# V gathered as four slots of 32 tokens, summed in four strips of PE; dots and V spread over all stages of a streaming encoder step

## The chip, the cores and the metric

One Trainium2 chip; the program runs on 1 core. The metric is the time of one execution on the device in microseconds (us), median of the runs. Everything is float32.

## The reference

One step of a hybrid encoder, one layer: RMSNorm, one input projection, two mixers (attention with forget gates, and a gated recurrence in chunks, HGRN2), an output projection, a residual; then RMSNorm and PEER, a retrieval of single-neuron experts; a final RMSNorm. There are 512 prompt tokens, 16 meta tokens and 64 sample tokens of width 1024. The part that the change touches is PEER:

```python
def block(xb):                      # tokens x 1024
    q = (xb @ w_query).reshape(T, PEER_HEADS, 2, PEER_HALF)
    s = jnp.einsum('thcd,hcnd->thcn', q, sub_keys)
    sa, ia = lax.top_k(s[:, :, 0], PEER_TOPK)
    sb, ib = lax.top_k(s[:, :, 1], PEER_TOPK)
    ...
    top_s, top_j = lax.top_k(cand, PEER_TOPK)
    eidx = jnp.take_along_axis(cidx, top_j, axis=-1)
    gate = jax.nn.softmax(top_s.astype(jnp.float32), axis=-1).astype(xb.dtype)
    act = jax.nn.gelu(jnp.einsum('thkd,td->thk', expert_u[eidx], xb), approximate=False)
    return jnp.einsum('thk,thkd->td', gate * act, expert_v[eidx])
```

With 8 heads and 16 experts a head, each token reads 128 rows of U and 128 rows of V, 4 KB each, from two tables of 16384 rows in HBM.

## The kernel before

**Tiles and stages.** Tokens go in five tiles of 128 partitions. Tile 0 holds the 64 sample tokens and the 16 meta tokens (its PEER part only the 64 sample tokens, folded: 64 columns with two experts side by side in the partitions); tiles 1 to 4 hold the prompt. A loop over t = 0 to 4 runs one stage a tile: attention, head by head; the recurrence (places "levels", "masks", "gram1", "gram2", "norm"); "out" and "rows" (output projection, norm, query projection); then top-k, which ends with the indices (`chosen`, L1540). Stage 0 holds the projections of all tiles too.

**Gathers.** For each of 576 columns (64 of tile 0, 128 of each other tile) GpSimd's queue (POOL) gathers one row of U for each of the 128 tokens (512 KB), and later one row of V. DVE multiplies the U tile with h2 and sums each row (a dot, `dot`, L1311). After all dots of a tile ACT applies gelu, DVE multiplies with the gates (`weights`, L1329). For V, ACT scales an identity by the weights (L729, a diagonal of 128 x 128) and PE adds diagonal times V into PSUM (`weighted`, L949): two matmuls with 512 columns each a gather, which the trace counts as four records since each float32 matmul makes two.

**Order.** Everything is written out by hand. `PLACES` says how many dots and V's are done at each place of a stage: in stage t the dots of tile t-1 from "start" to "rows" (none in top-k), the V's of tile t-2 from "start" to "rows" and V's of tile t-1 in "top". POOL walks the same list, U and V in turn, and waits before each gather for a free place of a ring (`u_free`, `v_free`): 5 places for U, 4 for V, so U and V share one queue in order. PE runs the V's of a place between its other work (scores, turned probabilities and so on), and frees each V's place by itself. DVE runs the dots of a place after the place's own work (in a head after the scores' mask and maximum).

**The end.** Of the V columns 288 are early (`EARLY`: 64, 96, 96, 32 of tiles 0 to 3). The other 288, and the 128 dots of tile 4, come in a loop behind stage 4 (L571, L862, L1193, L1580): in each group of 16 columns PE sums 10 and DVE sums 6 by weighted additions (L1580); DVE adds PE's sum (L1592), and `finish` (L1547) normalizes tile by tile. Early sums are kept in HBM (`y_dram`).

Of the kernel before, what the change touches and what calls it, by code (L numbers as in the profile page):

```python
# [28 lines left out]
P = 128  # L29
D = 1024  # L30
# [33 lines left out]
RING_U, RING_V, RING_L = 5, 4, 4  # L64

EARLY = [64, 96, 96, 32]
PARTS = len(EARLY)

DVE_SLOTS = [1, 4, 7, 9, 12, 15]
PE_SLOTS = [j for j in range(GROUP) if j not in DVE_SLOTS]  # L70
ND, NPE = len(DVE_SLOTS), len(PE_SLOTS)
WO_RING = 5

KEYS_FROM = 2
# [10 lines left out]
FIRST_TOP = 27  # L85
# [20 lines left out]
def build(nc, x_prompt, x_sample, cache_kt, cache_v, cache_logf, state_hgrn, meta_tokens, w_in,  # L106
# [4 lines left out]
    with ExitStack() as ctx:  # L111
# [3 lines left out]
        def sem(name):  # L115
# [20 lines left out]
        y_part = spare[:, RING_L:RING_L + PARTS, :]  # L136
        ring_p = arena[:, 0:NPE * D].rearrange("p (r n) -> p r n", r=NPE)
        ring_d = arena[:, NPE * D:(NPE + ND) * D].rearrange("p (r n) -> p r n", r=ND)
# [16 lines left out]
        diag_v = sb("diag_v", [P, RING_V * P])  # L155
# [10 lines left out]
        k_pr = sb("k_pr", [P, HEADS * PROMPT_KEYS])  # L166
        k_prompt = k_pr[:, :].rearrange("p (h k) -> p h k", h=HEADS)
# [59 lines left out]
        b_in, u_free, p_free, d_free, gelu_done, wgt_done, diag_done = (sem(n) for n in (  # L227
            "b_in", "u_free", "p_free", "d_free", "gelu_done", "wgt_done", "diag_done"))
        masks_in, masks_ready, h2_copied, h2_doubled, wo_used = (sem(n) for n in (
            "masks_in", "masks_ready", "h2_copied", "h2_doubled", "wo_used"))  # L230
        y_even_added, y_odd_added = sem("y_even_added"), sem("y_odd_added")
# [14 lines left out]
        p_in = [sem(f"p_in{i}") for i in range(NPE)]  # L246
        d_in = [sem(f"d_in{i}") for i in range(ND)]
# [78 lines left out]
        def early_columns(t):  # L326
            cols = columns_of(t)
            return cols[0:EARLY[t]] if 0 <= t < PARTS else range(0)

# [4 lines left out]

        plan, dots_taken, values_taken = {}, 0, 0
        for t in range(TILES):
            for place, n_dots, n_values in PLACES:
                cols = columns_of(t - 1) if t else range(0)  # L340
                n_dots = min((n_dots * len(cols)) // SLOTS, len(cols) - dots_taken)
                of_dots = list(cols[dots_taken:dots_taken + n_dots])
                dots_taken = 0 if place == "top" else dots_taken + n_dots
                tile = t - 1 if place == "top" else t - 2
                early = early_columns(tile)
                n_values = min((n_values * min(len(early), 96)) // 96, len(early) - values_taken)
                if place == "top" and t == 1:
                    n_values = min(FIRST_TOP, len(early))
                if place == "rows" or place == "top" and t == TILES - 1:
                    n_values = len(early) - values_taken  # L350
                of_values = list(early[values_taken:values_taken + n_values])
                values_taken = 0 if place == "rows" else values_taken + n_values
                plan[t, place] = (of_dots, of_values, tile)

        value_order = [k for key in plan for k in plan[key][1]]
        value_rank = {k: i for i, k in enumerate(value_order)}

        def late_groups(t):

            return T_GROUPS - len(early_columns(t)) // GROUP  # L360


        late = [(t, S_GROUPS + T_GROUPS * t - late_groups(t)) for t in range(1, TILES)]
        late_total = sum(late_groups(t) for t in range(1, TILES))
# [1302 lines left out]
```

## Time and profile before

| what | us |
|---|---|
| median of 3 runs | 2475.39 |
| lowest, highest run | 2458.23, 2478.68 |
| span of the profiled execution, first to last instruction | 2471.6 |

For the profiled execution the span is given and no time around it; the median of the runs is 3.8 us above this span. The profile's page lists busy time per engine (PE matmul, PEld weight load, DVE, ACT, POOL), a span cut in slices, the chain of work that ended last, and groups of instructions. The granted clock of PE is given as a share of its full 2.4 GHz. A POOL gather instruction counts as busy while it writes its descriptors, not while data moves.

### The profile page before, as it was taken

The page shows a single profiled execution, that of the slowest core. Times are in us where ns is not written, and L with a number is a line of the kernel's source. Part 1 is how long each engine was busy: PE and PEld are TensorE (multiplying, and loading weights), DVE is VectorE, ACT ScalarE, POOL GpSimd, SP SyncE. Part 2 cuts the span into 40 slices and gives each one's busy share as a digit, 9 for nine tenths or more (in the row PEclk, how much of TensorE's full clock was granted, in tenths as well). Part 3 has the DMA queues.
Part 4 walks back from the last instruction along what each step waited for, and adds up shares of the span by engine and source line. Part 5 has one row for each costly group of instructions (what it writes and reads, how often), then busy time and mean ns, then how long its engine had stood idle before and what let it go on. Part 6 is the DMA issues. An engine that isn't in the chain of part 4 may idle for free.

```text
span 2471.6 us, 16009 instructions
## 1 busy us (share of the span) xinstructions
PE 1772.0 (72%) x4768; PEld 800.5 (32%) x4768; DVE 1439.0 (58%) x2873; ACT 393.7 (16%) x873; POOL 1385.1 (56%) x1197
## 2 busy tenths in 40 slices
PE   5899967346865766876777886777797556566886
PEld 2444433133422422323332433332342112222332
DVE  3335230785777756846765667665582666656544
ACT  2122211111211210211211221211121110000210
POOL 3012100344577667468756557756746577777775
PEclk8789988557986889987889997888999788878899
DMA  9211343457789899789989879889979899999997
GB/s 304 76 52 52 136 152 143 155 207 254 269 278 338 286 341 332 253 291 324 332 336 376 283 262 359 313 326 343 336 246 372 318 357 378 376 361 411 409 382 303
DMA packets 198074, 705.84 MB, mean 286 GB/s; under 512 B 22400, under 2 KB 24656, under 8 KB 195824
## 3 DMA queue, kind: packets, MB, share of 16 engines
q0 software_dynamic: 171552, 629.78, 69.6%
q1 hardware_dynamic: 26448, 75.18, 8.5%
q8 instruction: 34, 0.56, 0.1%
q14 instruction: 40, 0.33, 0.0%
HBM read 688.40 MB, written 16.19 MB: 285 GB/s over the span
## 4 chain that ended last, share of the span: by engine, by line
POOL 26%; PE 23%; DMA 20%; issue 9%; DVE 9%; ACT 3%; DVEq 0%; ACTq 0%; POOLq 0%
POOL arena L505 26%; DMA arena<-peer_expert_v,idx_all 11%; PE PD L949 10%; DMA arena<-peer_expert_u,idx_all 7%; PE PD L884 4%; DVE arena L1311 2%; PE PB L1147 2%; DMA lev<-w_out 2%; PE PC L949 1%; DVE w L1432 1%; PE PC L1045 1%; PE PB L1169 1%; PE PA L1185 1%; ACT L647 1%; DVE w L1430 1%
## 5 line engine op out<-in xcount | busy, mean ns | idle before, releaser
L1311 DVE SCALAR_TENSOR_TENSOR arena<-arena,h 128x1024 f32<-128x1024 f32 x576 | 699.0, 1223 | 381.1 <-DMA arena<-peer_expert_u,idx_all 378.0
L505 POOL DMA_INDIRECT arena<-peer_expert_u,idx_all x576 | 683.4, 1186 | 397.2 <-issue 164.0
L505 POOL DMA_INDIRECT arena<-peer_expert_v,idx_all x576 | 644.5, 1119 | 352.8 <-PE PD L949 213.9
L949 PE MATMUL PD<-arena,diag_v 128*128 128x512 f32 x1152 | 612.7, 680 | 225.8 <-ACT diag_v L729 129.8
L949 PEld LDWEIGHTS PD<-arena,diag_v 128*128 128x128 f32 x1152 | 233.4, 215 | 571.0 <-issue 306.8
L949 PE MATMUL PC<-arena,act 128*128 128x512 f32 x360 | 202.1, 710 | 119.0 <-DMA arena<-peer_expert_v,idx_all 80.2
L949 PE MATMUL PD<-arena,act 128*128 128x512 f32 x360 | 199.2, 698 | 81.2 <-DMA arena<-peer_expert_v,idx_all 79.5
L1580 DVE SCALAR_TENSOR_TENSOR lev<-arena,dots_all,lev 128x1024 f32<-128x1024 f32 x108 | 138.7, 1285 | 131.1 <-DMA arena<-peer_expert_v,idx_all 104.8
L884 PE MATMUL PD<-arena 128*128 128x512 f32 x384 | 174.3, 608 | 0.0
L729 ACT ACTIVATE diag_v<-consts,dots_all 128x128 f32<-128x128 f32 x288 | 107.3, 396 | 319.9 <-PE PD L949 306.6
L949 PEld LDWEIGHTS PC<-arena,act 128*128 128x128 f32 x360 | 75.5, 223 | 245.5 <-issue 190.2
L949 PEld LDWEIGHTS PD<-arena,act 128*128 128x128 f32 x360 | 72.2, 215 | 207.9 <-issue 201.7
L884 PEld LDWEIGHTS PD<-arena 128*128 128x128 f32 x384 | 72.7, 194 | 85.3 <-issue 84.3
L872 ACT ACTIVATE act<-consts,dots_all 128x128 f32<-128x128 f32 x180 | 54.1, 387 | 258.0 <-PE PD L949 132.4
L1147 PE MATMUL PB<-lev,rows_t 128*128 128x512 f32 x160 | 84.8, 685 | 12.6 <-DMA lev<-w_out 6.9
L1169 PE MATMUL PB<-arena,rows_t 128*128 128x512 f32 (+1 forms) x160 | 73.9, 622 | 5.6 <-ACT rows_t L819 5.6
L756 ACT ACTIVATE w<-PA,small 64x576 f32<-64x576 f32 (+5 forms) x48 | 25.3, 528 | 321.5 <-DVE small L1367 318.8
L646 ACT ACTIVATE small<-small 128x1 f32<-128x1 f32 (+1 forms) x17 | 3.5, 204 | 421.1 <-DVE small L1225 421.1
L1169 PE MATMUL PC<-arena,rows_t 128*128 128x512 f32 (+1 forms) x160 | 69.5, 592 | 0.0
L539 POOL TENSOR_TENSOR diag_v<-diag_v,small 128x32 f32<-128x32 f32 x1 | 0.2, 246 | 113.6 <-ACT diag_v L690 113.6
L1045 PE MATMUL PC<-v_pr,w 128*128 128x64 f32 (+2 forms) x240 | 44.2, 312 | 24.5 <-ACT w L774 24.5
L1364 DVE TENSOR_TENSOR PA<-PA,consts 128x128 f32<-128x128 f32 (+4 forms) x56 | 13.9, 249 | 74.0 <-PE PA L1026 73.8
(260 smaller groups left out, 1679.9 us busy)
## 6 DMA issues: line engine op xcount, KB each, us to landing
lev<-w_out SPq DMA_DIRECT2D x40, 512.0 KB, 7.8
arena<-w_in SPq DMA_DIRECT2D x8, 2048.0 KB, 14.5
arena<-peer_expert_u,idx_all POOLq DMA_INDIRECT x576, 6.1
arena<-peer_expert_v,idx_all POOLq DMA_INDIRECT x576, 6.2
arena<-w_in POOLq DMA_DIRECT2D x4, 2048.0 KB, 8.6
arena<-peer_w_query POOLq DMA_DIRECT2D x8, 1024.0 KB, 8.2
act<-staged SPq DMA_DIRECT2D x4, 1796.0 KB, 7.2
staged<-arena POOLq DMA_DIRECT2D x7, 1024.0 KB, 11.5
```

The costliest lines, as they stand in the source:

```text
L505: pool.indirect_dma_start(slot, None, table[0], bass.IndirectOffsetOnAxis(ap=idx_all[:, k:k + 1], axis=0)).then_inc(arrived, 16)
L647: eng.activation(rstd[:, 0:n], rstd[:, 0:n], ACT.Exp, scale=-0.5).then_inc(root_ready, 1)
L729: eng.activation(diag_v[:, (n % RING_V) * P:(n % RING_V + 1) * P], base, ACT.Copy, scale=dots_all[:, k:k + 1]).then_inc(vdiag_done, 1)
L756: eng.activation(w1[0:m, D * (a % 2):D * (a % 2) + n], score_psum(a, n)[0:m, :], ACT.Exp, bias=negmax[0:m, h:h + 1], accum_out=psums[0:m, ...
L872: eng.activation(act[:, place:place + P], ident, ACT.Copy, scale=dots_all[:, bass.ds(at, 1)]).then_inc(diag_done, 1)
L884: last = pe.matmul(out, x[:, c * P:(c + 1) * P], weights[:, c, :], start=(c == 0), stop=(c == DC - 1))
L949: ins = pe.matmul(psum[:, half * 512:(half + 1) * 512], diag, value[:, half * 512:(half + 1) * 512], start=first, stop=last)
L1045: last = pe.matmul(PC[0:m, h * HD:(h + 1) * HD], w2[0:k, at:at + m], value_rows(t, q0, i, k, h // (HEADS // KV_HEADS)), start=(i == 0), st ...
L1147: last = pe.matmul(PB[:, half * 512:(half + 1) * 512], rows_t[:, c * P:(c + 1) * P], w_out_sb[:, slot, half * 512:(half + 1) * 512], start ...
L1169: last = pe.matmul(psum[0:nq, half * 512:half * 512 + 512], rows_t[:, c * P:c * P + nq], w_query_sb[:, c, first:first + 512], start=(c == ...
L1311: eng.scalar_tensor_tensor(out=slot, in0=slot, scalar=1.0, in1=h2[:, :], op0=ALU.mult, op1=ALU.mult, accum_out=out).then_inc(free, 1)
L1580: eng.scalar_tensor_tensor(out=x1, in0=ring_d[:, i, :], scalar=dots_all[:, bass.ds(at, 1)], in1=x1, op0=ALU.mult, op1=ALU.add).then_inc(d_ ...
```

## The change

1. **V by slots.** A gather of V now brings, for one strip of 32 tokens, four experts of each: partition 32 q + i holds expert slot q of token i. A tile's 128 gathers stay 128, with a table of indices of its own (`idx_v`, copied in 16 blocks of 32 x 32 on DVE) and weights moved the same way (`strip_weights`, 16 block copies on ACT). The weights of a gather become a 128 x 32 matrix, so that one matmul adds the four slots and gives 32 output rows; gathers for strips 0 to 3 follow one another.
2. **Quads.** PE takes four gathers at once (`weighted_quad`): it waits for all four landings and four matrices, then runs, for each half of 512 columns, one matmul a strip: 8 matmuls. Each place is freed by its strip's matmul of the second half. The early V ring keeps 4 places.
3. **Places.** Stage 1 has the 64 dots of tile 0 and no V; stage 2 128 dots and all 64 V of tile 0; stages 3 and 4 128 dots and all 128 V of tiles 1 and 2. 20 of 128 dots stand in ten steps of top-k (16 before the new indices), and V stand also behind each half of the query projection. Weights, gelu and the copy of h2 move behind top-k.
4. **End.** The V of tiles 3 and 4 (256) and the dots of tile 4 come behind stage 4, written out, all V on PE, none on DVE; 12 V of tile 3 are issued as soon as the weights' space is free, 16 are kept for the end of the dots. The V ring there has 12 places (16 on two engines before), the U ring 8 (4 before). `finish` runs once for tiles 0 to 2 and once for tiles 3 and 4.

The diff, cut to what orders the work:

```diff
-RING_U, RING_V, RING_L = 5, 4, 4
-EARLY = [64, 96, 96, 32]
-DVE_SLOTS = [1, 4, 7, 9, 12, 15]
+RING_U, RING_V = 5, 4
+RING_L, RING_P = 8, 12
+RING_D = 8
+STRIP, QUAD = 32, 4
+TABLES = 3
+PARTS = TILES - 2
+LEFT = 16
-PLACES = [("start", 9, 4)] + [(f"head{h}", 6, 2) for h in range(HEADS)] + [
-    ("levels", 4, 8), ("masks", 8, 3), ("gram1", 0, 2), ("gram2", 0, 2),
-    ("norm", 6, 6), ("out", 11, 0), ("rows", SLOTS, 14), ("top", 0, 34)]
+DOT_PLACES = [("start", 9)] + [(f"head{h}", 5) for h in range(HEADS)] + [
+    ("levels", 4), ("masks", 6), ("gram1", 3), ("gram2", 3), ("norm", 5), ("out", 8), ("rows", 30)] + [
+    (f"top{i}", 2) for i in range(TOP_STEPS)]
+VALUE_PLACES = [("start", 2)] + [(f"head{h}", 1) for h in range(HEADS)] + [
+    ("levels", 2), ("masks", 1), ("gram1", 1), ("gram2", 1), ("norm", 2), ("rows", 2), ("pq0", 3), ("pq1", 3), ("top", 7)]
+GATHER_PLACES = [("start",)] + [(f"head{h}",) for h in range(HEADS)] + [
+    ("levels",), ("masks",), ("gram1",), ("gram2",), ("norm", "out"), ("rows", "pq0", "pq1"),
+    tuple(f"top{i}" for i in range(TOP_STEPS)) + ("top",)]
...
+            for t in range(1, TILES):
+                pool.wait_ge(chosen, t)
+                for places in GATHER_PLACES:
+                    of_keys = [k for place in places for k in dots_at.get((t, place), ())]
+                    of_values = [n for place in places for n in values_at.get((t, place), ())]
+                    n_values = 0
+                    for i in range(max(1, len(of_keys))):
+                        if of_keys:
                             k = of_keys[i]
+                            pool.wait_ge(u_free, k + 1)
+                            gather_u(k, ring_u[:, k % RING_U, :], u_in[k % RING_U])
+                        until = len(of_values) * (i + 1) // max(1, len(of_keys))
+                        for n in of_values[n_values:until]:
+                            pool.wait_ge(v_free, n + 1)
+                            gather_v(*early_of(n), ring_v[:, n % RING_V, :], v_in[n % RING_V])
+                        n_values = until
...
+            pool.wait_ge(pq_done, 2 * TILES)
+            for n in range(RING_P):
+                gather_late(n)
+            pool.wait_ge(chosen, TILES)
...
+            for m, k in enumerate(columns_of(TILES - 1)):
+                if m >= RING_L:
+                    pool.wait_ge(l_free, m - RING_L + 1)
+                gather_u(k, ring_l[:, m % RING_L, :], l_in[m % RING_L])
+                until = RING_P + (SLOTS - LEFT - RING_P) * (m + 1) // SLOTS
+                for n in range(taken, until):
+                    gather_late(n)
+                taken = until
+            for n in range(taken, 2 * SLOTS):
+                gather_late(n)
...
-            def weighted(psum, diag, value, first, last):
+            def weighted_quad(psum, t, n, ring, slot, at, free):
+                strips = strips_of(t)
                 for half in range(2):
-                    ins = pe.matmul(psum[:, half * 512:(half + 1) * 512], diag,
-                                    value[:, half * 512:(half + 1) * 512], start=first, stop=last)
-                return ins
+                    for i in range(QUAD):
+                        c = (n + i) % strips
+                        ins = pe.matmul(psum[c * STRIP:(c + 1) * STRIP, half * 512:(half + 1) * 512],
+                                        diag_v[:, (at + i) % RING_D * STRIP:((at + i) % RING_D + 1) * STRIP],
+                                        ring[:, slot + i, half * 512:(half + 1) * 512],
+                                        start=(n + i < strips), stop=(n + i >= strips * (STRIP - 1)))
+                        if half:
+                            ins.then_inc(free, 1)
 
             def early_values(t, place):
...
+                    for slot in range(QUAD):
+                        pe.wait_ge(v_in[(n + slot) % RING_V], 16 * ((n + slot) // RING_V + 1))
+                    pe.wait_ge(vdiag_done, n + QUAD)
+                    weighted_quad(PD, tile, i, ring_v, n % RING_V, n, v_free)
...
+                    early_values(t, f"pq{n}")
...
                     for i in range(n):
                         last = eng.max(val[:, i, 0:8], values[i])
                     link(last)
+                    some_dots(t, f"top{step}")
...
+                for row, col, to_row, to_col in blocks_of(t):
+                    at = t % TABLES * SLOTS + to_col
+                    eng.tensor_copy(idx_v[to_row:to_row + STRIP, at:at + STRIP], e_part[0][row:row + STRIP, col:col + STRIP])
                 eng.tensor_copy(idx_all[:, first:first + n], e_part[0][:, 0:n]).then_inc(chosen, 1)
```

## Rows read from the trace of the kernel before

**Rows 1.** The page's first part: busy time, share and instructions per engine.
```profile
PE 1772.0 (72%) x4768; PEld 800.5 (32%) x4768; DVE 1439.0 (58%) x2873; ACT 393.7 (16%) x873; POOL 1385.1 (56%) x1197
```

**Rows 2.** Stretches: us; busy (count) PE, PEld, DVE, ACT, POOL; clock; DMA; GB/s.
```profile
467.00:696.00 229.00, 141.86 (x438) 78.64 (x439) 172.16 (x434) 40.69 (x84) 117.34 (x91) 0.76 0.71 247
696.00:1054.00 358.00, 236.59 (x656) 113.21 (x655) 252.54 (x563) 55.68 (x123) 234.91 (x194) 0.81 0.87 308
1054.00:1453.00 399.00, 303.10 (x815) 138.55 (x813) 253.57 (x562) 70.22 (x156) 265.09 (x225) 0.88 0.88 319
1453.00:1850.00 397.00, 302.47 (x849) 141.60 (x850) 255.75 (x569) 71.53 (x155) 262.77 (x224) 0.88 0.88 317
1850.00:2472.00 622.00, 410.12 (x741) 151.12 (x739) 336.61 (x430) 73.65 (x207) 447.77 (x418) 0.86 0.95 366
```

**Rows 3.** The line that writes the indices (five times): min/median/max ns, starts.
```profile
L1540 DVE CAST idx_all<-lev x5: 194/226/227, 467.2 to 1849.7; 128x128 int32<-128x128 f32 x4, 128x64 int32<-128x64 f32 x1
```

**Rows 4.** The chain that ended last, by engine.
```profile
POOL 26%; PE 23%; DMA 20%; issue 9%; DVE 9%; ACT 3%; DVEq 0%; ACTq 0%; POOLq 0%
```

**Rows 5.** The timeline, attention of stage 3: start us, us, engine, line.
```profile
1095.33 1.22 DVE L1311 SCALAR_TENSOR_TENSOR arena<-arena,h 128x1024 f32<-128x1024 f32 x1
...
1095.51 1.85 POOL L505 DMA_INDIRECT arena<-peer_expert_u,idx_all  x1 [0.30 <-issue]
...
1097.66 0.94 POOL L505 DMA_INDIRECT arena<-peer_expert_u,idx_all  x1 [0.30 <-issue]
```

**Rows 6.** Stretches: attention of stage 3, its top-k, the tail twice (columns: rows 2).
```profile
1100.00:1190.00 90.00, 55.56 (x147) 26.73 (x146) 57.70 (x105) 12.53 (x42) 72.78 (x57) 0.77 0.93 332
1403.00:1453.00 50.00, 46.63 (x104) 18.14 (x102) 49.01 (x191) 10.04 (x25) 26.68 (x26) 1.00 0.81 277
2009.00:2277.00 268.00, 158.71 (x241) 54.68 (x240) 171.43 (x242) 20.93 (x64) 206.38 (x193) 0.80 0.98 376
2330.00:2450.00 120.00, 105.20 (x230) 41.00 (x228) 49.28 (x39) 16.43 (x51) 93.57 (x86) 1.00 0.99 378
```

**Rows 7.** The chain in order of time, top-k of stage 3: start us, us, what.
```profile
1402.53 5.53 DMA arena<-peer_expert_v,idx_all
...
1408.10 3.71 PE PD L949 x8
...
1417.47 2.00 PE PD L949 x4
1419.46 0.26 issue
...
1441.67 5.84 DMA arena<-peer_expert_v,idx_all
...
1454.41 4.97 DMA arena<-peer_expert_v,idx_all
```

**Rows 8.** The chain in order of time, from the last gather to the last scaling.
```profile
2453.79 6.34 DMA arena<-peer_expert_v,idx_all
...
2461.86 1.23 DVE lev L1592
...
2467.30 1.28 DVE lev L1557
```

**Rows 9.** Who waited for whom: us in total, times, longest.
```profile
POOL arena L505 <- PE PD L949: 213.9, 154, 13.4
```

**Rows 10.** PE's timeline, attention of stage 3: the matmuls of two V.
```profile
1148.27 5.50 PE L949 MATMUL PD<-arena,diag_v 128*128 128x512 f32 x8 [5.49 <-ACT diag_v L729]
```

**Rows 11.** The chain in order of time, attention of stage 3: one V.
```profile
1187.05 3.75 PE PD L949 x4
```

**Rows 12.** Groups by line: xcount, busy us, mean ns of one, idle before.
```profile
L1311 DVE SCALAR_TENSOR_TENSOR arena<-arena,h 128x1024 f32<-128x1024 f32 x576 | 699.0, 1223 | 381.1 <-DMA arena<-peer_expert_u,idx_all 378.0
...
L1580 DVE SCALAR_TENSOR_TENSOR lev<-arena,dots_all,lev 128x1024 f32<-128x1024 f32 x108 | 138.7, 1285 | 131.1 <-DMA arena<-peer_expert_v,idx_all 104.8 <-DMA lev<-x_dram 17.6 <-DVE lev L1592 3.5
```

**Rows 13.** Groups by line and form: the query product, 128 and 64 columns of weights.
```profile
L1169 PE MATMUL PB<-arena,rows_t 128*128 128x512 f32 x128 | 58.2, 614 | 4.5 <-ACT rows_t L819 4.5
...
L1169 PE MATMUL PB<-arena,rows_t 128*64 128x512 f32 x32 | 15.7, 654 | 1.1 <-ACT rows_t L819 1.1
```

More of the change, by code:

```diff
@@ new lines, in value_column, with blocks_of @@
+        def value_column(t, n):
+            strips = strips_of(t)
+            return n % strips, n % strips * STRIP + n // strips
+        def blocks_of(t):
+            for c in range(strips_of(t)):
+                for q in range(P // STRIP):
+                    row, col = (c * STRIP, q * STRIP) if t else (q // 2 * N_SAMPLE + c * STRIP, q % 2 * STRIP)
+                    yield row, col, q * STRIP, c * STRIP
+        dots_at, values_at = {}, {}
+        for t in range(TILES):
+            cols, taken = columns_of(t - 1) if t else range(0), 0
+            for place, n in DOT_PLACES:
+                n = min(n * len(cols) // SLOTS, len(cols) - taken)
+                if place == DOT_PLACES[-1][0]:
+                    n = len(cols) - taken
+                dots_at[t, place] = cols[taken:taken + n]
+                taken += n
+            first, count = (0, 0) if t < 2 else (0, SLOTS // 2) if t == 2 else (SLOTS // 2 + SLOTS * (t - 3), SLOTS)
+            taken = quads_taken = 0
+            for place, quads in VALUE_PLACES:
+                quads_taken += quads
+                until = count // QUAD * quads_taken // (SLOTS // QUAD) * QUAD
+                values_at[t, place] = range(first + taken, first + until)
+                taken = until
+            assert taken == count
@@ L1497, in sixteen @@
                         eng.sem_inc(read, 1)
+                    some_dots(t, f"top{step + 1}")
                     for i in range(n):
@@ L1500, in sixteen @@
                     link(last)
+                    some_dots(t, f"top{step + 2}")
                     for i in range(n):
@@ L1503, in sixteen @@
                     link(last)
-                if t:
-                    weights(t - 1)
-                sixteen(scores, [tk_left[:, i, :] for i in range(2 * ph)], tk_val, tk_idx, ps_read)
+                    some_dots(t, f"top{step + 3}")
+                sixteen(scores, [tk_left[:, i, :] for i in range(2 * ph)], tk_val, tk_idx, 0, ps_read)
                 pairs = TOPK * TOPK
@@ new lines, in _, with finish @@
+                some_dots(t, "top9")
+                if t:
+                    eng.wait_ge(top_done, t + 1)
+                    weights(t - 1)
+            eng.wait_ge(h2_copied, TILES)
+            for m, k in enumerate(columns_of(TILES - 1)):
+                eng.wait_ge(l_in[m % RING_L], 16 * (m // RING_L + 1))
+                dot(ring_l[:, m % RING_L, :], dots_all[:, k:k + 1], l_free)
+            weights(TILES - 1)
+            def finish(t0, t1):
+                for t in range(t0, t1):
+                    x1 = x1_all[:, t * D:(t + 1) * D]
+                    y = y_part[:, t, :] if t < PARTS else (PC, PA)[t - PARTS][:, :]
+                    link(eng.tensor_tensor(x1, x1, y, ALU.add))
+                    link(eng.tensor_tensor_reduce(rows_t[:, :], x1, x1, 1.0, 0.0, ALU.mult, ALU.add, ss[:, t - t0:t - t0 + 1]))
+                inverse_root(t1 - t0, D)
+                for t in range(t0, t1):
+                    x1 = x1_all[:, t * D:(t + 1) * D]
+                    eng.scalar_tensor_tensor(out=x1, in0=x1, scalar=rstd[:, t - t0:t - t0 + 1], in1=rows[:, :],
+                                             op0=ALU.mult, op1=ALU.mult).then_inc(y_ready, 1)
```

307 lines of the change are left out of this document (108 added, 199 removed).

## The prediction

> **What bounds the kernel now.** I read first the busy shares [rows 1] and the table of stretches cut at the five ends of top-k [rows 2, 3]. No engine is full: PE is busy 72% of the span, POOL 56%, DVE 58%. The stretches show the shape: 467 us before the first index exists, then stages 1 to 4 of 229, 358, 399 and 397 us (the cuts are rounded to the microsecond), then 622 us of tail. POOL's count in each stretch is the number of gathers issued in it, to within two: 91, 194, 225, 224, 418, together the 1152 of the kernel. The DMA engines are busy 0.87 or 0.88 of stages 2 to 4 and 0.95 of the tail. So the gathers, 512 KB each, are what the time after 467 us is made of: 1.77 us a gather in stages 3 and 4 (399/225), 1.49 in the tail (622/418). The chain that ended last agrees: POOL 26%, DMA 20%, PE 23% [rows 4].
>
> What one gather costs is in four rows. POOL alone: 0.94 us and 0.30 us of issue, so one per 1.24 us; a gather that begins under a dot of DVE takes 1.85 us, because it ends only after the dot (1095.33 to 1096.55) has [rows 5]. When the DMA engines are 0.98 busy: 193 gathers in 268 us, 1.39 us each; the stretch without dots gives the same, 86 in 120 us [rows 6]. In the attention of stage 3: 57 in 90 us, 1.58 each. From issue to landing: 4.97 to 5.84 us in top-k, where few are in flight [rows 7], 6.34 for the last of all [rows 8].
>
> **What becomes of the gathers.** The change moves them: 64, 192, 256 and 256 in stages 1 to 4, 384 behind (12 of them need no new index). The tail loses 34, stages 3 and 4 gain 31 and 32. That alone would be good. But the early V ring keeps 4 places, and they now hold one quad: PE waits for all four landings, and the next quad's V can be issued only when PE has freed a place. Before, each place was freed by itself, after its own four matmul records, while the other three were in flight; POOL stood behind PE for 213.9 us in all [rows 9]. After, two quads never overlap. POOL takes its list in order, so the U behind a blocked V wait too, and the U ring of 5 doesn't help. I therefore cost a quad as one round trip:
>
> - From the issue of its first V to that of its last there are, in the code's order, 4 to 8 issue steps, since U stand between (6 in the heads and in "rows"); over the 32 quads of a full stage 182 steps. A step costs 1.24 us (POOL alone) to 1.58 us (attention). I take 1.4: the rate of full DMA engines is 1.39, and there are fewer dots per us than in the attention now.
> - Last V to landing: 4.97 to 6.34; I take 5.5, as in the top-k rows, since the queue drains in each wait.
> - PE until it frees the first place. If the four strips run side by side, a quad is two matmul times, as one V was before: four records, 2.00 us at the full clock of 2.4 GHz [rows 7], 3.75 at half of it [rows 11]. Which clock: in top-k the granted clock is 1.00 and eight records take 3.71 us; in the attention it is 0.77 [rows 6], and eight take 5.50, behind 5.49 us of idle PE [rows 10]. A quad will stand behind some 10 us of idle PE, so I take 3.7.
> - Issue and semaphores: 0.26 [rows 7] and a little, 0.3.
>
> A round trip: 5.5 + 3.7 + 0.3 = 9.5 us beside its steps. A full stage: 182 x 1.4 + 32 x 9.5 = 255 + 304 = 559 us. The one or two U that are issued between two quads lie inside the wait. In two places PE is away when a quad lands: over mix and w_out (from the norm quads to those of "rows"), and over h2 with the first query product; and the last norm quad now stands behind U whose ring places are freed by the "out" dots, which come after mix. I put 5 to 35 us on these together, for no row shows them, and take 20. **Stages 3 and 4: 580 us each**, 2.27 us a gather.
>
> Stage 2 has 192 gathers, 16 quads, and 7 U between most of the quads of the heads (7 x 1.4 = 9.8, as long as the round trip). There the wait is covered, in "rows" and top-k it isn't: four rounds of 8 steps (21 us each) and four of 6 (18 us), 156 us for 82 gathers. The other 110 at 1.77 are 195, and half of the gaps above 10: **360 us**, as now; 335 to 400.
>
> Stage 1 has only U and is bound by its own chain: **229 us**, as now. Of the 64 dots 7 leave "rows", 8 stand in top-k before the indices. Within 8 us either way.
>
> **The other parts.** Dots in top-k: 16 of the 20 stand before the new indices, 16 x 1.23 [rows 12] = 20 us on DVE, which is full there (49.01 of 50 us [rows 6]); seven quads of some 18 us each need longer than the 50 us plus these 20, so they hide it; without that cover it would cost stages 3 and 4 20 us each. The block copies of the indices, 16 of about 0.2 us (a cast of 128 columns takes 0.227 [rows 3]), add 3.6 us a stage on DVE, hidden the same way; those of the weights lie on ACT, busy for 70 of the 399 us of stage 3 [rows 2]. Narrow diagonals save ACT time that nobody waits for. The loads of y_part and of x1 stay ahead of the last V. The tail's 108 weighted sums on DVE (138.7 us [rows 12]) and its 18 additions go: off the path, as the DMA engines are 0.95 busy there.
>
> **Tail.** From the last early V on, 384 gathers at 1.39 = 534 us; the wait of that last quad (9.5 us) lies under the 12 prefetched V (15 us). With 16 V of tile 3 kept back, gelu and the new diagonals of tile 4 have 22 us of cover. The V ring of 12 holds three quads: a quad's 4 steps, landing and PE, 5.6 + 6.3 + 3.7 = 15.6 us, lies inside 12 gathers (16.7). The end: landing 6.3, PE 3.7, two additions, two squares, a root, two scalings and a store, some 15 us by the last rows (one of each takes 2461.86 to 2468.58 there, with its root [rows 8]): 25 us, 7 more than now.
>
> **Sum.** 467 + 229 + 360 + 580 + 580 - 9.5 + 534 + 25 = 2765.5 us against the span of 2471.6. The runs' median lies 3.8 us above that span, which I carry: **2770 us**, 12% slower.
>
> **A rule of the Trainium skill.** Of strips beside each other no row speaks: the narrow matmul of the trace, 64 columns of weights on 512, is no shorter, 654 ns against 614 [rows 13], and it stands alone on its strip. By the Trainium skill ("TensorE: Matmul & The Clock Gate", Part 3: Packing small matmuls) matmuls on different column groups run at once, three of them 2.38 times as fast, starting some 4 ns apart; by that the quad is about two matmul times, as in the forecast. Against it stands "TensorEngine Tiling (Array Packing)", Key Properties, also of the Trainium skill: a change of tiling mode drains the engine, and each quad would change it twice. Neither says how the two passes of a float32 matmul, which the trace counts as two records, are interleaved. No run here shows it. This leads to the first rival.
>
> **Rivals.**
> 1. The strips run one after the other. Then the first place is free after five of eight matmuls. Four take 5.50 us in the attention [rows 10], so five 6.9 instead of 3.7: +3.2 us x 32 = +102 us in each of stages 3 and 4, +25 in stage 2, and the 144 V alone in the tail cost 1.72 instead of 1.39 (+48): 3047. Half beside each other: about 2880. For: no row shows strips together; against: their outputs don't overlap.
> 2. The round trip is short: landing 5.0, full clock (2.0), steps of 1.24. A stage is 182 x 1.24 + 32 x 7.3 = 459, 470 with the gaps; stage 2 340, tail gathers 500: 467 + 229 + 340 + 940 - 7 + 500 + 25 = 2494 and 4: about 2500, within a hair of now. For: top-k shows each of these ends; against: not together with idle PE.
> 3. The other side: the ring doesn't decide, and the gathers go at the pace of the DMA engines, because PE is freed of three quarters of its V time. A gather takes 0.98 x 1.39 = 1.36 us of them; of stage 4's 0.88 x 397 = 349 us, 224 gathers explain 305, so 44 belong to other loads [rows 2, 6]. Stages 3 and 4 then take (256 x 1.36 + 44)/0.98 = 400 us each, stage 2 311: 467 + 229 + 311 + 800 + 534 + 25 = 2366 and 4: 2370. So even this gains in stage 2 and the tail alone. It decides from a round trip (with its steps) of 12 us instead of 17.5. For: DMA is 0.88 busy now, PE for 303 of stage 3's 399 us [rows 2]; against: every landing in the trace takes 4.97 us or more, and steps, landing and PE follow one another by the code.
>
> **Numbers.** The forecast 0.50, rival 1 0.24, rival 2 0.14, rival 3 0.12. The forecast alone spans 2620 to 2880. The range that holds 8 in 10 takes in rival 2 and most of what lies between the forecast and rival 1: 2490 to 2990. A run of this kernel can tell 1% from no change. Faster by over 1%: 0.12 (rival 3); within 1%: 0.07 (the lower half of rival 2); slower: 0.81.
>
> **What would show it.** In stages 3 and 4 POOL should wait on PE's V matmuls some 4 to 5 us per quad (32 times a stage), DMA share fall from 0.88 to about 0.67 ((256 x 1.36 + 44)/580), the granted clock fall below 0.8, and the ends of top-k move from 1453 and 1850 to about 1620 and 2190. The tail should shrink to about 560 us. V quads of 8 matmuls that take 2 to 4 us say side by side, 7 to 13 one after the other. A stage 3 of under 440 us would prove the round trip wrong.

## The result, and the profile after

The changed kernel takes 2877.4 us (median of 4 runs, 2874.1 to 2882.1) against 2475.0 us before: a ratio of 1.163, with a 95% interval of 1.158 to 1.169. The forecast was 2770 us, so the direction was right and the size short by 107 us. The profiled execution spans 2872.0 us.

No engine came nearer to being full. The busy shares of the changed kernel, against [rows 1]:

```profile
PE 1294.1 (45%) x5200; PEld 529.4 (18%) x5200; DVE 1288.3 (45%) x2805; ACT 371.5 (13%) x1038; POOL 1282.5 (45%) x1197
```

PE lost 478 us of work, as the four strips promise, and its idle time grew by 878 us. Where, the stretches between the ends of top-k say (columns as in [rows 2]; the index line starts at 466.1, 699.8, 1145.9, 1740.2 and 2339.5):

```profile
466.00:700.00 234.00, 113.21 (x418) 65.53 (x416) 164.81 (x435) 27.41 (x54) 79.34 (x61) 0.65 0.51 174
700.00:1146.00 446.00, 165.44 (x596) 71.73 (x596) 256.15 (x585) 48.73 (x130) 232.26 (x195) 0.66 0.70 249
1146.00:1740.00 594.00, 212.18 (x936) 83.17 (x936) 255.25 (x576) 67.22 (x203) 268.25 (x256) 0.64 0.68 239
1740.00:2340.00 600.00, 223.66 (x976) 92.36 (x976) 258.73 (x589) 69.14 (x203) 274.41 (x257) 0.62 0.67 237
2340.00:2872.00 532.00, 212.08 (x1040) 41.88 (x1040) 183.51 (x299) 78.10 (x301) 371.07 (x384) 0.61 0.99 395
```

Against the kernel before, stages 2 to 4 are 88, 196 and 202 us longer, stage 1 is 5 longer, and the tail is 89 us shorter. In stages 3 and 4 POOL's work barely grew, while the DMA share fell from 0.88 to 0.68: the engines that move the rows are waiting to be asked. Whom POOL waits for, in the whole kernel:

```profile
POOL arena L520 <- PE PD L982: 561.3, 71, 19.8
POOL arena L514 <- DVE arena L1338: 238.4, 40, 20.2
```

The first row answers to the 213.9 us of [rows 9]. In stages 3 and 4 alone it is 487.9 us in 62 waits, 7.6 us for each of the 64 quads; the wait for DVE is 7.5 us there, and nearly all the rest of the second row lies in stages 1 and 2. One round trip of a quad in the attention of stage 3, from the chain in order of time (start us, us, what):

```profile
1300.35 0.94 POOL arena L520
...
1305.38 0.94 POOL arena L520
1306.32 0.31 issue
1306.63 0.94 POOL arena L514
1307.57 0.30 issue
1307.87 6.36 DMA arena<-peer_expert_v,idx_v
1314.23 0.24 issue
1314.47 3.73 PE PD L982 x16
1318.20 0.13 issue
1318.33 0.94 POOL arena L520
```

Between two quads there are 18.0 us (1300.35 to 1318.33): 7.5 of issue steps, 6.36 from the issue of the last V until it has landed, 3.73 on PE. No V of another quad moves meanwhile. The next round in the chain takes 18.9 us.

### The profile page after: what moved, and what is told of

Same layout as the page of the kernel before. It is cut to its first block, busy times and chain, and to the rows that moved or that the text cites. A ratio compares the mean times of both kernels' runs of the same rounds, so it can differ in the third digit from the quotient of the medians.

```text
span 2872.0 us, 16209 instructions
## 1 busy us (share of the span) xinstructions
PE 1294.1 (45%) x5200; PEld 529.4 (18%) x5200; DVE 1288.3 (45%) x2805; ACT 371.5 (13%) x1038; POOL 1282.5 (45%) x1197
## 4 chain that ended last, share of the span: by engine, by line
PE 25%; POOL 24%; DMA 23%; issue 9%; DVE 8%; ACT 2%; DVEq 0%; POOLq 0%; SPq 0%; ACTq 0%
DMA arena<-peer_expert_v,idx_v 20%; POOL arena L520 12%; POOL arena L514 12%; PE PD L982 11%; PE PD L914 3%; PE PB L1204 3%; PE PC L1204 2%; DVE arena L1338 2%; DMA arena<-peer_expert_u,idx_all 2%; DMA lev<-w_out 1%; PE PB L1182 1%; PE PA L982 1%; DVE w L1459 1%; PE PC L1080 1%; PE PC L982 0%
## 5 line engine op out<-in xcount | busy, mean ns | idle before, releaser
L520 POOL DMA_INDIRECT arena<-peer_expert_v,idx_v x576 | 575.5, 999 | 748.9 <-PE PD L982 561.3
L514 POOL DMA_INDIRECT arena<-peer_expert_u,idx_all x576 | 649.8, 1128 | 498.3 <-DVE arena L1338 238.4
L982 PE MATMUL PD<-arena,diag_v 128*32 128x512 f32 x1280 | 312.2, 987 | 1041.6 <-DMA arena<-peer_expert_v,idx_v 1020.5
L982 PEld LDWEIGHTS PD<-arena,diag_v 128*32 128x32 f32 x1280 | 64.3, 154 | 1236.8 <-issue 1236.8
L751 ACT ACTIVATE diag_v<-consts,gate_all 128x32 f32<-128x32 f32 x576 | 135.2, 309 | 638.1 <-PE PC L982 278.4
L982 PE MATMUL PC<-arena,diag_v 128*32 128x512 f32 x512 | 110.2, 1008 | 230.8 <-DMA arena<-peer_expert_v,idx_v 223.1
L982 PE MATMUL PA<-arena,diag_v 128*32 128x512 f32 x512 | 98.5, 906 | 70.7 <-DMA arena<-peer_expert_v,idx_v 70.7
L982 PEld LDWEIGHTS PC<-arena,diag_v 128*32 128x32 f32 x512 | 21.4, 154 | 320.3 <-issue 320.3
L1080 PEld LDWEIGHTS PC<-v_pr,w 128*128 128x128 f32 (+2 forms) x240 | 41.5, 240 | 61.0 <-issue 31.3
L1338 DVE DVE_READ_ACCUMULATOR arena<-arena,h 128x1 f32 x576 | 47.6, 83 | 0.0
```

The lines of the kernel that those rows point to most:

```text
L514: pool.indirect_dma_start(slot, None, peer_expert_u[0], bass.IndirectOffsetOnAxis(ap=idx_all[:, k:k + 1], axis=0)).then_inc(arrived, 16)
L520: pool.indirect_dma_start(slot, None, peer_expert_v[0], bass.IndirectOffsetOnAxis(ap=idx_v[:, k:k + 1], axis=0)).then_inc(arrived, 16)
L751: return eng.activation(diag_v[:, at * STRIP:(at + 1) * STRIP], consts[:, C_FOLD:C_FOLD + STRIP], ACT.Copy, scale=gate_all[:, k:k + 1])
L982: ins = pe.matmul(psum[c * STRIP:(c + 1) * STRIP, half * 512:(half + 1) * 512], diag_v[:, (at + i) % RING_D * STRIP:((at + i) % RING_D + 1 ...
L1080: last = pe.matmul(PC[0:m, h * HD:(h + 1) * HD], w2[0:k, at:at + m], value_rows(t, q0, i, k, h // (HEADS // KV_HEADS)), start=(i == 0), st ...
L1338: eng.scalar_tensor_tensor(out=slot, in0=slot, scalar=1.0, in1=h2[:, :], op0=ALU.mult, op1=ALU.mult, accum_out=out).then_inc(free, 1)
```

## The experiments

The theory (A): the four places of the early V ring hold exactly one quad, so the round trip of a quad (its issue steps, the landing, PE) can't overlap the next one's, and this sets stages 2 to 4. Rivals: (B) PE's time for the sums sets them; (C) the new places of the dots, DVE and the U ring do. In every run below the tail keeps its quads, unless said otherwise. The stages of all runs but the last three, which change the tail alone, in us, read from the starts of the index line, with one profile each (the last column is the time of the run; a median only for the first two rows and the last):

| kernel | first index | stage 1 | 2 | 3 | 4 | tail | time |
|---|---|---|---|---|---|---|---|
| before | 467 | 229 | 358 | 399 | 397 | 622 | 2475.0 |
| after | 466 | 234 | 446 | 594 | 599 | 532 | 2877.4 |
| pairs | 468 | 233 | 420 | 485 | 494 | 528 | 2630.5 |
| V first | 468 | 234 | 381 | 498 | 507 | 526 | 2615.5 |
| pairs, V first | 471 | 233 | 407 | 479 | 479 | 525 | 2596.5 |
| single V | 465 | 233 | 415 | 457 | 464 | 525 | 2560.9 |
| single V, V first | 467 | 233 | 369 | 440 | 430 | 523 | 2463.1 |
| single V, V first, sums a head later | 465 | 233 | 368 | 441 | 443 | 522 | 2474.2 |
| single V, V first, 4 U and 5 V places | 467 | 234 | 385 | 466 | 459 | 522 | 2535.0 |
| single V, V first, 3 U and 6 V places | 468 | 240 | 430 | 495 | 500 | 536 | 2671.8 |
| single V, 6 U and 3 V places | 467 | 231 | 421 | 535 | 545 | 528 | 2726.3 |

### The round trip: pairs, single V, and the order of the list

**Pairs.** PE takes two V at a time, so one pair can be in flight while the other is summed.

```
+UNIT = 2
...
-                    for i in range(QUAD):
+                    for i in range(unit):
...
-                for n in values_at.get((t, place), ())[::QUAD]:
+                for n in values_at.get((t, place), ())[::UNIT]:
...
-                    for slot in range(QUAD):
+                    for slot in range(UNIT):
...
-                    pe.wait_ge(vdiag_done, n + QUAD)
-                    weighted_quad(PD, tile, i, ring_v, n % RING_V, n, v_free)
+                    pe.wait_ge(vdiag_done, n + UNIT)
+                    weighted_quad(PD, tile, i, ring_v, n % RING_V, n, v_free, UNIT)
```

The last argument is new (`unit=QUAD` where it is left out), and the tail leaves it out.

> PE takes the early V two at a time instead of four; the ring keeps its four places, so one pair can be in flight while PE sums the other; order of the gathers and everything else as after the change. Theory A (the round trip of a quad through a ring of one quad sets stages 2 to 4): half of each round trip is now covered, stage 3 falls from 594 to 430-480 us, stage 2 from 446 to 390 or less, the whole from 2877 to 2500-2620 us. Rival B (PE's time at the V sums sets these stages): the sums now use two strips at once instead of four, PE's V time rises, the stages stay or grow, 2870-2950 us. Rival C (the places of the dots, DVE and the U ring of 5 set them): no change within 2%, 2830-2900 us. The tail keeps its quads and should stay at 532 us by all three.

Measured: 2630.5 us, stage 3 485, just past the upper end expected for it, stage 2 420. B and C expected no gain; 247 us came back.

**V first.** One line is added to POOL's list: the four V of a quad are issued one behind the other. PE still takes whole quads.

```
                         until = len(of_values) * (i + 1) // max(1, len(of_keys))
+                        until = -(-until // 4) * 4
```

> Only the order of POOL's list is changed inside each place: the four V of a quad are issued one right after the other, as early as the first of them, and the U that stood between them follow behind. PE still waits for whole quads. Theory A: the steps of a round trip fall from 5.7 on average to 3 (from 182 to 96 in a full stage), and the U are issued inside the wait for the landing; at 1.4 us a step stage 3 falls from 594 by up to 120 to 475-530 us, the whole to 2620-2750 us. Rival B (PE's V time): no change, 2850-2900 us. Rival C (dots, DVE, U ring): no gain or slower, since U come later, 2850-2950 us.

Measured: 2615.5 us, stages 3 and 4 shorter by 97 and 92 us. The 86 steps that left the round trips of a full stage are worth 1.1 us each; A put them at 1.4. Stage 2 lost 65 us, from 446 to 381. The changed kernel's PE work is untouched here, so B alone can't hold.

**Both.** Pairs, and the list rounded to 2 in place of 4, so that two V at a time come ahead of the U.

> Both: V taken by PE two at a time, and the two V of a pair issued one behind the other ahead of the U. Theory A: each pair's round trip has one step less and the other pair covers it; stage 3 410-450 us, the whole 2460-2560 us, at most 60 us below the kernel with pairs alone. Rival B: 2870-2950 us. Rival C: 2830-2900 us.

Measured: 2596.5 us, above the range that A gave. The two edits don't add: by A each takes away part of the same wait. Stage 2 is even longer than with whole quads and all four V ahead, 407 us against 381.

**Single V.** The same edit as for the pairs, with `UNIT = 1`.

> PE takes each early V by itself as soon as it has landed, as the ring of the kernel before was freed; the strips stay (32 tokens a slot, two halves), so no two strips need run together. Theory A: no round trip of a group is left, each place is freed by itself; stage 3 400-440 us, the whole 2440-2540 us. If the time is well above that of the pairs, PE's time per V counts too (rival B): one V alone costs what two columns of matmuls cost, 3.7 us at half clock instead of 0.9 in a quad, +2.8 x 128 = 350 us of PE in a full stage, and the stage stays near 590. Rival C: 2830-2900 us.

Measured: 2560.9 us, again better than the pairs but short of A's number (stage 3 457, expected 400 to 440). Rival B said that PE's added work would eat the gain. It did grow, and the gain stayed; stages 3 and 4 of the kernel with single V (columns as in [rows 2]):

```profile
1113.00:1570.00 457.00, 308.61 (x926) 101.48 (x926) 254.24 (x580) 69.08 (x203) 289.19 (x256) 0.89 0.85 314
1570.00:2034.00 464.00, 311.42 (x944) 105.07 (x942) 256.84 (x586) 70.73 (x203) 304.00 (x262) 0.89 0.85 309
```

PE works 96 us more in stage 3 than in the changed kernel, yet the stage is 137 us shorter. The granted clock rises from 0.64 to 0.89 and the DMA share from 0.68 to 0.85. In these two stages POOL waits for PE 156.7 us in place of 487.9. So B falls: PE's work can grow by these 96 us and the stage still becomes shorter.

**Single V and V first.** Both edits, rounding to 4.

> PE takes the early V one by one, and POOL issues the four V of a quad one right after the other with the U behind. In the run with single V (order unchanged) stages 2 to 4 took 415, 457 and 464 us. Theory A2 (what is left is a loop of one head: in PE's order the V of a head stand ahead of the scores of the next head, those ahead of the mask and the dots on DVE, the dots free the places of the U ring, and the V stand behind U 6 and 7 of the head in POOL's list): with V ahead of the U the loop has a whole head of slack, stage 2 falls to 350-380 us, stages 3 and 4 to 430-455, the whole to 2470-2530 us. Rival D (stages 3 and 4 now go at the pace of the attention as in the kernel before, 1.77 us a gather, whatever the order): stages 3 and 4 stay at 450-465, the whole 2515-2560 us.

Measured: 2463.1 us, beside 2482.8 for the kernel before on the same chip, one run of each; a kernel's runs scatter by about 1%, so this is no measured gain over before. It is 14% below the changed kernel, with the same gathers at the same places. D expected 450 to 465 for stages 3 and 4; they take 440 and 430, and stage 2 369. A2's numbers for the stages came out, the whole a little below its range. POOL's waits of the whole kernel (for PE they were 561.3 us in the changed kernel, 172.0 with single V alone):

```profile
POOL arena L515 <- DVE arena L1340: 223.9, 54, 19.7
...
POOL arena L521 <- PE PD L984: 135.0, 68, 19.1
```

**The sums a head later.** A2 had two links: the V stand behind U 6 and 7 in POOL's list, and V sums stand ahead of the next scores on PE. The first was just cut; here the second is cut as well.

```
             def early_values(t, place):

-                for n in values_at.get((t, place), ())[::UNIT]:
+                lagging = ["start"] + [f"head{h}" for h in range(HEADS)]
+                due = list(values_at.get((t, place), ())) if place not in lagging else []
+                before = {**dict(zip(lagging[1:], lagging)), "levels": lagging[-1]}.get(place)
+                due = list(values_at.get((t, before), ())) + due
+                for n in due[::UNIT]:
```

> As the run before (single V, V ahead of U), and PE sums the V of a head only behind the scores of the next head, so that the landing of V no longer stands ahead of those scores in PE's order. Theory A2: the loop is cut; PE's waits for V landings fall, stages 2 to 4 are each 15-40 us shorter than in the run before, the whole 2400-2480 us. Rival D (pace of the attention or of the ring of four, not the loop): within 10 us a stage of the run before; longer, if the later freeing of the four V places decides.

Measured: stages 2 and 3 within 2 us, stage 4 13 us longer, 2474.2 us. The edit did what it should: from 1080 to 1980 PE's waits for landings of V fell from 183.7 to 151.9 us. A2 expected 15 to 40 us a stage of that and got nothing: with V ahead of the U the loop no longer decides, and cutting one link was enough. D expected no gain, and a longer time "if the later freeing of the four V places decides". That fits the longer stage 4, as POOL's wait for PE in stages 3 and 4 rose from 130.4 to 150.8 us, but one run of each doesn't show it.

### How nine places are shared

The two rings have nine places of 512 KB in SBUF. Three runs divide them otherwise.

```
-RING_U, RING_V = 5, 4
+RING_U, RING_V = 4, 5
```

> Single V, V ahead of U (stages 2 to 4: 369, 440, 430; 2463 us), and the nine places divided as 4 for U and 5 for V instead of 5 and 4. Theory A (the few V places still hold the gathers back: POOL stood 130 us behind PE in stages 3 and 4 together): stages 3 and 4 10-30 us shorter each, the whole 2405-2445 us. Rival D (the pace of the attention and of the DMA engines, 0.88 to 0.90 busy): 2455-2475 us. Rival E (four U places now hold it): 2480 us or more.

> As the run before with 3 places for U and 6 for V. Theory A: POOL's waits on PE nearly go, but the U ring of 3 gives 3 x 1.24 us of lead against a landing of 5 us, so DVE's dots come in bursts; 2420-2480 us. Rival E: the U ring decides, stages 2 to 4 longer than with 4 and 5, 2500 us or more. Rival D: 2455-2475 us.

Measured: 2535.0 and 2671.8 us. Rival E came true in both. More V places did what A says of them, and the U paid for it. POOL's waits in stages 3 and 4 with 4 U and 5 V places, then with 3 and 6:

```profile
POOL arena L515 <- DVE arena L1340: 156.0, 39, 15.5
...
POOL arena L521 <- PE PD L984: 59.9, 41, 10.3
```

```profile
POOL arena L515 <- DVE arena L1340: 289.6, 73, 16.0
...
POOL arena L521 <- PE PD L984: 6.9, 19, 1.4
```

With 5 and 4 the two rows were 19.9 and 130.4 us. The wait moves from PE to DVE and grows on the way.

The other direction: 6 U and 3 V places, single V, three V issued ahead of the U and the fourth behind (the rounding above with 3).

> Single V, and the nine places divided as 6 for U and 3 for V; three V of a quad are issued ahead of the U, the fourth behind them. So far 5 and 4 gave 2463 us, 4 and 5 gave 2535, 3 and 6 gave 2672: each U place fewer cost 72 and 137 us, and POOL stood behind DVE's dots where it had stood behind PE. Theory U (the U ring, refilled a landing behind the dots, sets stages 2 to 4): one more U place gives a further 20-40 us, 2420-2445 us, and beats the kernel before. Rival A (with three places the V decide: POOL stands behind PE's sums for more than the 130 us it does with four): stages 3 and 4 20-50 us longer each, 2480-2560 us.

Measured: 2726.3 us (6 runs, 1.101 times the kernel before, 1.097 to 1.105). My theory U fell, and rival A's 20 to 50 us a stage were too small: stages 3 and 4 are 95 and 115 us longer than with 5 and 4. POOL's wait on PE in them:

```profile
POOL arena L521 <- PE PD L984: 357.6, 120, 20.5
```

It was 130.4 us with four places. Of the divisions tried, 5 and 4 is the best, and both rings hold the gathers back on either side of it. The order of the list differs a little in this run (three V ahead and not four); what part that has was not tried.

### The tail: what the sums on DVE cost

In the tail of the kernel before POOL issued almost without a pause, 1.39 us a gather; after the change it does so again while there are dots, at 1.31. The stretches with and without dots in the changed kernel, which answer to the last two of [rows 6]:

```profile
2350.00:2640.00 290.00, 88.61 (x400) 16.88 (x400) 144.09 (x233) 28.52 (x121) 217.27 (x222) 0.57 1.03 409
2660.00:2830.00 170.00, 95.78 (x508) 19.79 (x512) 15.85 (x24) 37.43 (x149) 118.37 (x126) 0.69 1.03 409
```

222 gathers in 290 us are 1.31 us; 409 GB/s are 1.28 us for 512 KB. (Without dots it is 126 in 170, 1.35 us, with 19 us of waits for PE.) POOL's own mean is 0.98 and 0.94 us where it was 1.07 and 1.09 (206.38/193 and 93.57/86 in [rows 6]). The suspect was DVE: the change took 108 weighted sums off it, and a gather that began beside a dot took 1.85 us [rows 5]. Three runs put idle sums, whose results nobody uses, back into the tail of the changed kernel. In the first they are 86, behind two of every three dots:

```
                 dot(ring_l[:, m % RING_L, :], dots_all[:, k:k + 1], l_free)
+                if m % 3 < 2:
+                    link(eng.scalar_tensor_tensor(out=w1[:, 0:D], in0=w2[:, 0:D], scalar=1.0,
+                                                  in1=w2[:, D:2 * D], op0=ALU.mult, op1=ALU.add))
```

> The changed kernel, with 86 idle sums on DVE in the tail (one behind two of every three dots, two operands and the result in SBUF, 1024 elements, result used by nobody), which puts back 86 of the 107 weighted sums that the change took off DVE. Theory P (in the kernel before POOL's gathers were lengthened by DVE's work on SBUF, and that, not the DMA engines, made 1.39 us a gather): stretch with dots rises from 1.31 to 1.37-1.45 us a gather, the tail from 532 to 545-570 us, POOL's mean time of a gather rises to 1.1 us or more. Rival Q (the DMA engines set the tail, DVE's sums cost nothing): the tail stays within 5 us of 532.

In the second, `out` and `in0` are PB, which lies in PSUM, where PE's sums are kept.

> The same 86 idle sums at the same places, with one operand and the result in PSUM and the other operand in SBUF; DVE is as busy as in the run before. Theory P (it is the work on SBUF with two operands that lengthens the gathers): the tail within 8 us of 532, POOL's mean time of a gather as in the changed kernel. If the tail is as long as in the run before, it is DVE's time (later dots, later places of the U ring) and not SBUF.

In the third each of 90 sums waits for the landing of a late V and runs on a row of its own (cut to the sum; it stands after each dot and at two places behind the dots):

```
+                    if n % 16 in (1, 4, 7, 9, 12, 15):
+                        eng.wait_ge(p_in[n % RING_P], 16 * (n // RING_P + 1))
+                        link(eng.scalar_tensor_tensor(out=w1[:, 0:D], in0=w2[:, 0:D], scalar=gate_all[:, n:n + 1],
+                                                      in1=w1[:, 0:D], op0=ALU.mult, op1=ALU.add))
```

> The changed kernel with 90 idle sums on DVE in the tail, now as the removed ones stood: each waits for the landing of one late V (6 of 16), has a scalar per partition (1.28 us instead of 1.23), and adds to a running row in SBUF that nobody uses. Theory P2 (such sums, which begin when a landing frees them and not behind a dot, lengthen POOL's gathers, and that made 1.39 us a gather before): POOL's mean gather in the tail rises from 0.97 to 1.03-1.09 us, the tail from 532 to 550-575 us. Rival Q (DVE's sums have no part in the rate of the tail; it is another part of the change, such as the strips, the ring of 12 or the place of the U): the tail stays within 5 us of 532 as with the 86 sums behind dots.

Measured: tails of 532.7, 533.0 and 533.9 us, against 532.5 (the whole 2881.0, 2878.0 and 2874.9 us). The tails that P and P2 expected didn't come, Q's did. POOL's gathers of U and of V from 2350 to 2640, after the change and with the 86 sums in SBUF (count, busy, mean ns, idle before):

```profile
L514 POOL DMA_INDIRECT arena<-peer_expert_u,idx_all x123 | 120.0, 976 | 42.0 <-issue 37.3 <-DVE arena L1338 4.8
L520 POOL DMA_INDIRECT arena<-peer_expert_v,idx_v x99 | 97.3, 982 | 30.7 <-issue 29.3 <-PE PC L982 1.4
```

```profile
L514 POOL DMA_INDIRECT arena<-peer_expert_u,idx_all x118 | 117.9, 999 | 39.3 <-issue 35.0 <-DVE arena L1338 4.3
L520 POOL DMA_INDIRECT arena<-peer_expert_v,idx_v x101 | 101.9, 1009 | 31.6 <-issue 29.6 <-PE PC L982 1.7 <-PE PD L982 0.3
```

With operands in PSUM the means are 976 and 979 ns, as without any sums. So two operands in SBUF do lengthen gathers, by some 25 ns each here. The Trainium skill ("SBUF — State Buffer", Who interferes with whom) says that a DVE instruction with two inputs in SBUF contends with a GpSimd instruction that reads SBUF, and one with at most one, outside its two-port modes, doesn't; the trace agrees: from 2350 to 2640 some 76 gathers begin while a PSUM sum runs, and they take 0.94 us, as where no sum runs.

This doesn't clear the sums of the kernel before. What counts is how far into a sum a gather begins, and there they met otherwise. Its tail without dots (start us, us):

```profile
2399.60 1.28 DVE L1580 SCALAR_TENSOR_TENSOR lev<-arena,dots_all,lev 128x1024 f32<-128x1024 f32 x1 [2.17 <-DMA arena<-peer_expert_v,idx_all]
...
2399.79 1.91 POOL L505 DMA_INDIRECT arena<-peer_expert_v,idx_all  x1 [0.30 <-issue]
...
2402.00 0.94 POOL L505 DMA_INDIRECT arena<-peer_expert_v,idx_all  x1 [0.30 <-issue]
```

The gather that begins 0.19 us into the sum ends 0.82 us behind the sum's end; the next one meets none and takes 0.94. From 2330 to 2450, 33 of the 86 gathers begin while a weighted sum runs, early or late in it, and take 1.33 us on average; the other 53 take 0.94. That alone makes POOL's mean of 1.09, and with 0.30 us of issue the 1.39 us a gather, for POOL has hardly another wait there. The idle sums fell into step with the gathers: of the 83 that begin under one of the first run, 71 do so when it has run for 1.1 us or more, and only 5 become longer; of the 86 of the third run, from 2350 to 2830, 66 begin 1.0 to 1.1 us into it and are 0.09 us longer. So P's reading fits the trace of the kernel before, and the three runs show only that sums placed like this cost the changed kernel next to nothing. No run takes the sums off the kernel before, and the strips, the ring of 12 and the order of U and V were not tried one by one; what the sums alone were worth there stays open.

## Why the prediction was right or wrong

The 107 us by terms, measured less forecast: before the first index -1, stage 1 +5, stage 2 +86, stage 3 +14, stage 4 +19, the tail -17, the difference of run and span +2. They sum to 108.

**Right: the quad as one round trip.** The forecast's step for stages 3 and 4 (182 steps, 32 landings, 32 times PE) gave 580 us; they take 594 and 599. The signs named for it came: a DMA share of 0.68 and 0.67 for 0.67, a granted clock of 0.62 to 0.64, POOL behind PE in nearly each quad, though for 7.6 us where 4 to 5 were named. (Two signs don't follow from the forecast's own terms: these put the ends of top-k at 1636 and 2216, not 1620 and 2190, and the tail at 549.5, not 560; measured are 1740, 2340 and 532.5.) The runs show the cause: where PE takes V one by one and they are issued together, the same gathers take 440 and 430 us. Within the step, the landing was 5.8 to 6.5 us in the chain where I took 5.5 ("the queue drains in each wait"): at 6.2, 32 x 0.7 = 22 us a stage, more than the whole difference. The other terms held: over the two stages a step takes 1.35 us on average (1.4 taken), and from the landing to the next quad's first V it is 4.1 us in most rounds (3.7 + 0.3 taken).

**Right: strips side by side**, which decided against rival 1. At the full clock (granted 1.00 in both rows) a quad takes as long as one V alone (both PE's timeline; start us, us), the first from the changed kernel, the second from the kernel with single V:

```profile
1535.87 1.92 PE L982 MATMUL PD<-arena,diag_v 128*32 128x512 f32 x16 [2.04 <-ACT diag_v L751]
```

```profile
1208.90 1.90 PE L983 MATMUL PD<-arena,diag_v 128*32 128x512 f32 x4 [0.64 <-DMA arena<-peer_expert_v,idx_v]
```

At the half clock (granted 0.50), behind 12 us of idle PE, it takes 3.64 to 3.73, as forecast (3.7). Of the two rules weighed, "TensorE: Matmul & The Clock Gate", Part 3 of the Trainium skill, is borne out, at four strips in the time of one. Whether a change of mode drains the engine, no row here can tell: before this quad PE had been idle for 2.04 us.

**Wrong: stage 2, "There the wait is covered".** I took the 7 U between two quads of the heads (9.8 us) as work beside the round trip, and got 360 us; it takes 446. They aren't beside it, they are in it. The chain of stage 2 in the changed kernel:

```profile
757.53 6.47 DMA arena<-peer_expert_v,idx_v
764.00 0.24 issue
764.24 5.14 PE PD L982 x16
769.38 0.95 PE PC L1080 x6
770.32 0.53 PE PA L1061 x2
...
770.88 0.31 DVE PA L1391
...
771.84 1.15 DVE arena L1338 x2
772.99 0.26 issue
773.25 1.68 POOL arena L514
...
784.04 1.94 POOL arena L520
...
786.28 0.94 POOL arena L514
787.22 0.30 issue
787.52 6.21 DMA arena<-peer_expert_v,idx_v
```

Landing, quad, the scores of the next head (which stand behind the V in PE's order), mask and dot on DVE, a free U place, then nine gathers with the V among them, the ninth of which is the last V with its landing: 30.0 us a turn. The U ring of 5 is shorter than the 7 U that stand between quads, so "the U ring of 5 doesn't help" should have been "closes the loop". The runs bear this out: putting the V ahead of those U brought stage 2 to 381 us with whole quads, while single V with the old order left it at 415. The quad itself was also mis-sized there: tile 0 has two strips, so two V share each, and it takes 5.14 us (at a mean granted clock of 0.70) and not 3.7; once out of the loop this matters little (381 with quads, 369 with single V).

**Wrong in size: the tail.** The term "384 gathers at 1.39" was a rate of the kernel before, taken for that of full DMA engines. They run at 409 GB/s now against 376 and 378 in [rows 6], at a share of 0.98 or more in both: the share was not a ceiling. The forecast's tail of 549.5 us (534 + 25 - 9.5) came out as 532.5. That the weighted sums are "off the path, as the DMA engines are 0.95 busy there" isn't borne out: in the kernel before, POOL issued one gather right behind the other, and those that began under such a sum were longer. That 86 to 90 idle sums cost the changed kernel nothing doesn't settle it, as they met the gathers otherwise.

**Rival 3** (ring not deciding, 400 us a stage, 2370 in all) thought too well of the change without its ring: the nearest kernel, with single V and V first, takes 430 to 440 a stage and 2463 in all, and POOL still waits 130.4 us for PE in stages 3 and 4. Against before, that kernel's stages 1 to 4 are longer by 4, 11, 41 and 33 us and its tail is 99 us shorter. What it gains in the tail, it gives back in the stages to which the gathers moved. In these stages no run shows a gain from the PE time that strips side by side save; the tail kept its quads in every run, so what they are worth there is open.

## What to carry to other kernels

A ring must hold more than the consumer takes at once: where the group that is waited for is as long as the ring, each group's issue, its landing and the consumer's time stand in line, and the overlap that is lost can cost far more than a faster consumer saves. Before work is called a cover for a wait, follow what that work itself needs: if its buffers come free only through the engine that is waiting, it is part of the wait. And the order within an issue list is cheap to try: one line was worth 262 us in the changed kernel, and 98 with single V.

## What the runs showed that was not expected

- Ring places have steep prices on both sides: from 5 U and 4 V, one place moved to V costs 72 us, two cost 209, and one moved to U came with 263 (with the fourth V issued later).
- A DMA share of 0.95 to 1.0 was no proof of full engines: the same view shows 1.03 at 409 GB/s, 8% more bytes a second than the 378 at 0.99.
- 86 to 90 more DVE operations in the tail of the changed kernel, DVE up to 79% busy from 2350 to 2640, change it by at most 1.4 us.
- A gather is lengthened by the DVE instruction with two operands in SBUF under which it begins, the more the earlier it begins in it (only in the first moments, up to 0.06 us, some aren't): 1.91 us at 0.19 us into a sum, 1.00 at 1.03 us into a dot (2400.64 in the changed kernel), 0.94 under none. In the tail after the change, 109 of the 114 gathers that begin under a dot do so 1.0 to 1.1 us into it.
